# Retention, sample states, head norms and row mixing of layer 0 as steps between the spans of eight projection chunks

## The diff under test

The two gate projections, the state load, retention, sample states, norm and mixing become one stage, `project_and_retain`. Its TensorE queue has 24 slots, three spans of eight chunks (four of the swish gate, four of the Gelu gate), and behind each span one step: in slots 0 to 8 the nine blocks of the retention, the sample block first (`ORDER`); in 9 and 10 the sample states; in 11 to 22 for each head the mean product, the sums of squares and the widening; in 13 to 21 also a block of row mixing. PSUM banks 0 to 2 belong to the spans, which are now taken one by one; banks 3 to 7 to the steps.

The sums of squares are written by four products of 272 columns into four groups of 32 partitions, so root and reciprocal work on 272 columns; four products from 32 rows each (`widen`) spread the inverse over all partitions again. The gain is multiplied by 4 for that. The sample states' products read 32 of 64 rows each, and only four of eight sequences are spread. Scaling the rows of `VB` is done block by block (`scale_rows`). The row statistics run beside the rotary projection, the state load is issued there, and VectorE clears the rest of the state tiles, which now lie in `OT`. GpSimd splits weights and applies the gates; the outputs of the retention go to `R`, from which the output projection reads its first four tiles.

```diff
-    SAMPLE_STATE = view(Hf, 4 * T, NB, 2, 256)
+    SAMPLE_STATE = view(OTf, 4 * T, NB, 2, 256)
...
+    def sum_rows(dve, half):
+        dve.wait_ge(squared.sem, squared.at(half + 1))
+        dve.tensor_reduce(inv[:, GROUPS[half]], V_SQ, AX.X, ALU.add).then_inc(var.sem, 1)
+
+    def invert_rows(dve):
+        dve.memset(SAMPLE_STATE[0:64, :, :, 128:256], 0.0)
+        dve.memset(SAMPLE_STATE[64:128, :, :, 0:128], 0.0)
...
-    run(g.project, ws[0][0], HHL, KT, 4, To(R, 0, times=INV, rotate=(g.ROT, COS, SIN, OT[:, 0, :])), then=ws[2])
-    run(g.project, ws[2][0], HHL, KT, 4, To(OT, 0, func=ACT.Silu, times=INV), then=ws[3], meanwhile=Meanwhile([center_rows, scale_rows, gain_rows], root_rows))
...
-    run(g.project, ws[3][0], HHL, KT, 4, To(OT, 4, func=ACT.Gelu, times=INV), then=out)
...
+    CHUNKS = 8
+
+    def pick_gates(c, s, i):
+        return g.chunk(w_in, KT, (8 if c < 4 else 12) + c % 4), KT
...
+    run(g.project, ws[0][0], HHL, KT, 4, To(R, 0, times=INV, rotate=(g.ROT, COS, SIN, OT[:, 0, :])), then=(pick_gates, CHUNKS), loads=states,
+        meanwhile=Meanwhile([center_rows, lambda dve: sum_rows(dve, 0), lambda dve: sum_rows(dve, 1), invert_rows], root_rows))
...
+                for c in range(2, 7):
+                    fetch(c)
+                sp.wait_ge(a_taken.sem, a_taken.at(9))
+                sp.wait_ge(s_ready.sem, s_ready.at(9))
+                sp.dma_start(WT, io["mlp_wT"].rearrange("g s t -> s g t")).then_inc(tabled.sem, 16)
...
+                fetch(7)
+                for c in range(2):
+                    sp.wait_ge(w_split.sem, w_split.at(CHUNKS - 1 + c))
+                    sp.dma_start(g.slot(g.WRAW[c], KT), out_w[0](c, c, 0)[0]).then_inc(w_loaded[c].sem, 16)
...
+                for c in range(1, 6):
+                    split(c)
+                gate(0)
+                split(6)
+                gate(1)
+                split(7)
+                gate(2)
+                pool.wait_ge(w_loaded[0].sem, w_loaded[0].at(16 * (CHUNKS // 2 + 1)))
+                pool.wait_ge(full.sem, full.at(CHUNKS - 1))
+                g.halve(nc.gpsimd, 0, KT)
+                pool.wait_ge(mix_taken.sem, mix_taken.at(9))
+                for q in range(2):
+                    pool.wait_ge(activated.sem, activated.at(4 + q + 1))
+                    nc.gpsimd.tensor_tensor(OT[:, 4 + q, :], OT[:, 4 + q, :], U[q], ALU.mult)
+                gate(3)
...
+                def project_span(c, n):
+                    a, m = SPANS[n]
+                    hi, lo = g.slot(g.WHI[c % 2], KT), g.slot(g.WLO[c % 2], KT)
+                    if n == 0:
+                        pe.wait_ge(w_split.sem, w_split.at(c + 1))
+                    if c and n < 2:
+                        pe.wait_ge(span_free.sem, span_free.at(2 * c - 1 + n))
+                    if c and n == 2:
+                        pe.wait_ge(free.sem, free.at(c))
+                    for k in range(KT):
+                        last = g.pass_of(pe, PS[:, n, 0:m], (hi[:, k, :], lo[:, k, :]), (g.HH[:, k, a:a + m], g.HL[:, k, a:a + m]), k, KT)
+                    last.then_inc((span_full if n < 2 else full).sem, 1)
...
+                    for c in range(2):
+                        for r in range(2):
+                            last = pe.matmul(PS[:, 3 + 2 * r + c, :], KD_S[32 * r:32 * r + 32, pr * P:(pr + 1) * P],
+                                             VBD[pr][32 * r:32 * r + 32, 2 * c:2 * c + 2, :].rearrange("p a b -> p (a b)"), start=True, stop=True)
+                    last.then_inc(made.sem, 1)
+
...
+                    for n, (a, m) in enumerate(SPANS):
+                        last = pe.matmul(PS[:, 3 + n, 0:m], g.CENTER, R[:, h, a:a + m], start=True, stop=True)
+                    last.then_inc(meaned.sem, 1)
...
+                def sum_squares(h):
+                    pe.wait_ge(squared.sem, squared.at(h + 1))
+                    if h:
+                        pe.wait_ge(mix_taken.sem, mix_taken.at(3 * h - 1))
+                    for i in range(4):
+                        last = pe.matmul(PS[32 * i:32 * i + 32, 6, 0:272], g.ONES128[:, 0:32], SQ[:, 272 * i:272 * i + 272], start=True, stop=True)
+                    last.then_inc(summed.sem, 1)
+
+                def widen(h):
+                    pe.wait_ge(inverted.sem, inverted.at(h + 1))
+                    if h:
+                        pe.wait_ge(mix_taken.sem, mix_taken.at(3 * h))
+                    for i, b in enumerate((3, 4, 5, 7)):
+                        last = pe.matmul(PS[:, b, 0:272], g.ONES128[32 * i:32 * i + 32, :], RT[32 * i:32 * i + 32, :], start=True, stop=True)
+                    last.then_inc(widened.sem, 1)
...
+                scores(0)
+                for s in range(3 * CHUNKS):
+                    project_span(s // 3, s % 3)
+                    if s < 9:
+                        if s:
+                            keys_values(s)
+                        outputs(s)
+                        if s < 8:
+                            scores(s + 1)
+                    elif s < 11:
+                        sample_keys_values(s - 9)
+                    elif s < 23:
+                        (subtract_mean, sum_squares, widen)[(s - 11) % 3]((s - 11) // 3)
+                    if 13 <= s < 22:
+                        mix(s - 13)
...
+                def invert(h):
+                    dve.wait_ge(rooted.sem, rooted.at(h + 1))
+                    dve.reciprocal(RT, RT).then_inc(inverted.sem, 1)
+
+                def scale(h):
...
+                for s in range(3 * CHUNKS):
+                    take(s // 3, s % 3)
+                    if 1 <= s < 9:
+                        advance_state(s - 1)
+                    if s < 8:
+                        operands(s + 1)
+                    if s == 8:
+                        spread_values(0)
+                        spread_values(1)
+                    if s in (9, 10):
+                        sample_states(s - 9)
+                    if s == 9:
+                        dve.tensor_tensor(g.CENTER, IDENT, g.ONES128, ALU.subtract).then_inc(centering.sem, 1)
+                    if s == 11:
+                        causal_weights()
+                    if 11 <= s < 23 and (s - 11) % 3 == 1:
+                        invert((s - 11) // 3)
+                    if 11 <= s < 23 and (s - 11) % 3 == 2:
+                        scale((s - 11) // 3)
+                    if 13 <= s < 22:
+                        take_mixed(s - 13)
+                    if 11 <= s < 20:
+                        scale_rows(s - 11)
+                    if s >= 22:
+                        gate_mixed(s - 20)
...
+                for s in range(3 * CHUNKS):
+                    if s < 9:
+                        take_output(s)
+                    elif 11 <= s < 23 and (s - 11) % 3 < 2:
+                        (keep_and_square, root)[(s - 11) % 3]((s - 11) // 3)
+                    if s % 3 == 2:
+                        activate(s // 3)
...
-    run(retention)
-    run(new_sample_states)
-    run(g.tile_norm, [H[:, h, :] for h in range(4)], [OT[:, h, :] for h in range(4)], g.ONES128[:, :], [COL[:, h:h + 1] for h in range(4)],
...
-    run(g.project, out[0], HHL, KT, 8, To(residual=True, squares=True), then=g.columns(io["mem_w_kv"][0], KT, 8), lead=Lead([OT[:, t, :] for t in range(KT)], reload=io["xT"]),
+    run(project_and_retain)
+
+    run(g.project, out_w[0], HHL, KT, 8, To(residual=True, squares=True), then=g.columns(io["mem_w_kv"][0], KT, 8), lead=Lead([R[:, h, :] for h in range(HEADS)] + [OT[:, 4 + i, :] for i in range(4)], reload=io["xT"]),
```

370 lines of the change are left out of this document (212 added, 158 removed).

## What the kernel has to compute

```python
qa, ka, va, ga, ub, vb = _split(h @ w_in, EVEN_SIZES)       # 256, 256, 512, 512, 512, 512 columns
qa = _rope(qa, pos); ka = _rope(ka, pos) * (DK_A ** -0.5)
def step(S, inp):                                           # chunks of 128 tokens, 4 heads
    qc, kc, vc = inp
    a = jnp.einsum('bhnd,bhmd->bhnm', qc, kc) * dmask
    o = jnp.einsum('bhnm,bhmv->bhnv', a, vc) + jnp.einsum('bhnd,bhdv->bhnv', qc * q_dec, S)
    S = c_dec * S + jnp.einsum('bhmd,bhmv->bhdv', kc * k_dec, vc)
    return S, o
o_a = silu(ga) * _layer_norm(o_a, ret_gn_g)                 # per head, over 128 values
u = gelu(ub)
v_rows = _layer_norm(gelu(vb), mlp_norm_g)                  # per group of 128 values
o_b = u * (einsum('gts,bnsgd->bntgd', tril(w_s), v_rows) + b_s)
y = concatenate([o_a, o_b]) @ w_out
```

## Baseline

| stage of layer 0 | from, to (us) | TensorE busy | granted clock |
|---|---|---|---|
| gate chunks (`ws[2]`, `ws[3]`) | 201.1 to 304.9 | 99.70 of 103.84 | 0.95 |
| load of sample states | 304.9 to 319.8 | 0.00 of 14.86 | 0.57 |
| retention, prompt blocks | 319.8 to 352.2 | 32.10 of 32.40 | 0.93 |
| retention, sample block; sample states | 352.2 to 391.5 | 28.73 of 39.30 | 0.53 |
| head norm and row mixing | 391.5 to 463.5 | 33.10 of 72.00 | 0.71 |

### Profiler output for the unedited kernel

One profiled execution on the slowest core, in us unless ns is written; L12 is line 12 of the kernel. 1 busy time (PEld: TensorE's weight loads), 2 busy tenths in 40 slices (PEclk: granted clock), 3 DMA queues, 4 the chain that ended last, 5 costly groups with the idle time before them and its releaser, 6 DMA issues. The chain is left out here.

```text
span 3262.1 us, 43872 instructions
## 1 busy us (share of the span) xinstructions
PE 3026.4 (93%) x18151; PEld 2886.2 (88%) x18151; DVE 1566.7 (48%) x1881; ACT 538.7 (17%) x863; POOL 1033.1 (32%) x514
## 2 busy tenths in 40 slices
PE   7997859989999999999999996788999999999999
PEld 6987549879999999999899985478889999999999
DVE  4052463456634616435445456754357625526343
ACT  3111111252000000000211022532252000000000
POOL 3333033213434444333331122023113444334442
PEclk9998779999999999999998998899999999999999
DMA  3111121321111111111311111022311111111112
GB/s 121 46 33 39 25 81 41 96 100 51 44 41 51 36 49 45 40 50 33 101 51 34 34 42 44 15 94 59 120 56 54 41 44 45 42 49 43 40 49 80
DMA packets 274641, 175.92 MB, mean 54 GB/s; under 512 B 15390, under 2 KB 261534, under 8 KB 274526
## 3 DMA queue, kind: packets, MB, share of 16 engines
q1 hardware_dynamic: 265502, 169.83, 17.2%
q10 hardware_dynamic: 9024, 4.46, 0.5%
HBM read 158.00 MB, written 16.27 MB: 53 GB/s over the span
## 5 line engine op out<-in xcount | busy, mean ns | idle before, releaser
L327 PE MATMUL psum<-moving_hi,w_hi 128*128 128x384 f32 (+1 forms) x3888 | 1289.6, 332 | 58.0 <-DVE moving_lo L384 17.7
L328 PE MATMUL psum<-moving_lo,w_hi 128*128 128x384 f32 (+1 forms) x3888 | 1278.1, 329 | 0.0
L329 PE MATMUL psum<-moving_hi,w_lo 128*128 128x384 f32 (+1 forms) x3888 | 1278.1, 329 | 0.0
L289 POOL TENSOR_TENSOR w_hi<-w_raw,one 128x1024 fp32r<-128x1024 f32 (+2 forms) x236 | 406.8, 1724 | 2014.3 <-PE psum L329 1586.2
L327 PEld LDWEIGHTS psum<-moving_hi,w_hi 128*128 128x128 f32 x3888 | 738.9, 190 | 68.2 <-issue 54.2
L328 PEld LDWEIGHTS psum<-moving_lo,w_hi 128*128 128x128 f32 x3888 | 739.2, 190 | 1.9 <-issue 1.9
L329 PEld LDWEIGHTS psum<-moving_hi,w_lo 128*128 128x128 f32 x3888 | 738.3, 190 | 0.0
L294 POOL TENSOR_TENSOR w_lo<-w_raw,w_hi 128x1024 fp32r<-128x1024 f32 (+2 forms) x236 | 577.0, 2445 | 18.5
L368 DVE TENSOR_TENSOR residual<-psum,residual 128x768 f32 x192 | 130.1, 719 | 491.0 <-PE psum L329 490.3
L327 PE MATMUL psum<-hidden_hi,w_hi 128*128 128x384 f32 (+1 forms) x1056 | 344.6, 326 | 3.2 <-DVE hidden_lo L1907 3.2
L329 PE MATMUL psum<-hidden_hi,w_lo 128*128 128x384 f32 (+1 forms) x1056 | 345.1, 327 | 0.0
(11 more groups left out here) (330 smaller groups left out, 2799.9 us busy)
## 6 DMA issues: line engine op xcount, KB each, us to landing
w_raw<-in_ffn_w_gate SPq DMA_DIRECT2D x44, 512.0 KB, 3.8
w_raw<-in_ffn_w_up SPq DMA_DIRECT2D x44, 512.0 KB, 3.8
w_raw<-in_ffn_w_down SPq DMA_DIRECT2D x48, 384.0 KB, 3.3
w_raw<-in_od_w_in SPq DMA_DIRECT2D x22, 512.0 KB, 3.8
w_raw<-in_ev_w_in SPq DMA_DIRECT2D x20, 512.0 KB, 3.9
w_raw<-in_mem_w_kv SPq DMA_DIRECT2D x16, 512.0 KB, 3.7
work_h<-in_cache_mem_kT SPq DMA_DIRECT2D x4, 2048.0 KB, 8.8
work_h<-in_cache_mem_v SPq DMA_DIRECT2D x4, 2048.0 KB, 13.2
```

Of the source, the lines that this page charges most:

```text
L289: nc.gpsimd.tensor_tensor(hi, raw, ONE.to_broadcast([P, kt * P]), ALU.mult).then_inc(own.sem, 1)
L327: pe.matmul(out, sh, mh, start=(k == 0), stop=False)
L328: pe.matmul(out, sh, ml, start=False, stop=False)
L329: return pe.matmul(out, sl, mh, start=False, stop=(k == kt - 1))
```

## Timing with the edit

New time over old: 0.9754, so faster.

| | before | after |
|---|---|---|
| median of the runs | 3261.71 us (4 runs, 3260.0 to 3266.77) | **3181.03 us** (4 runs, 3178.76 to 3184.2) |
| ratio to before | | 0.9754, 95 % interval 0.9738 to 0.9769 |
| profiled execution, its span, granted clock | 3263.89 us, 3262.1 us, 0.960 | 3180.23 us, 3178.4 us, 0.972 |

The time falls by 80.7 us; 3187 was forecast, with 3167 to 3220 as range. The two profiled executions are 83.7 us apart, against 73.8 in the forecast's sum.

A forecast was written before the change was run, and what follows sets the result against it. Chunks and retention were TensorE-bound, the rest chains through other engines or a load. Terms 4.0 + 180.3 + 4 + 0.3 gave 188.6 against 262.4 us, 73.8 less: 3187.1 us, range 3167 to 3220.

The forecast's parts named there:

- the likeliest case: Whole kernel: chains hidden behind TensorE's spans, 73.8 us less, 3187.1 us; chance 0.78.
- the chains are not hidden: Interleaved stage: each of 24 slots waits for its step, 1.3 us a slot, 31 us, giving 3218; chance 0.13.
- the clock: Interleaved stage: clock falls between spans and stays at its lower level, +129 less 5.8 us, 3310; chance 0.05.
- late load or stores: Mixing tables ahead of slot 11, or chunk 7, come late: one wait up to 15 us, 3202; chance 0.04.
- widening, four heads: Norm: four products from 32 rows each, 1.5 us a head, 6.0 in all (2.0 to 8.0).
- sample block: Retention of sample positions behind the first span: 36 products on 8 columns, 14.7 us (9.0 to 16.5).
- slow part of the first span, and of the one behind the sample block: Low clock at the start and again after the sample block: 2.9 us each, the second 1 to 6.
- sample states: Eight products of 512 columns, pairs on different array rows: 5 us, between 3.7 and 7.5 in sequence.
- switches between steps: TensorE's queue outside the blocks: some 45 switches at 0.1 us, 4.5 us (0 to 12).
- squares: Norm: four products writing 32 partitions each, 0.5 us a head, 2.0 in all; 8.0 in sequence.
- clears and small reciprocal ahead of the rotation: VectorE ahead of the fourth rotation: two clears of 1.8 us and a 0.4 us reciprocal, +4.0 us (3 to 6).
- The check of the covers: Interleaved stage: whether VectorE's and ScalarE's legs fit behind TensorE's spans; every leg 1.5 us or more shorter than its cover.

The follow-up runs named there:

- the kernel with the order undone: Changed kernel, same steps, only their order in the interleaved stage undone (spans in two runs, retention and norm steps together): 3243.73 us, ratio 0.9946, stretch +55.7 us.
- the experiment in one row group: Changed kernel with a head's four widening products reading the same 32 rows instead of four different groups: 3192.23 us, ratio 0.9790, stretch +5.1 us.

## Review

### Why the prediction was right, and where its sum was off

The forecast was the likeliest case, and its mechanism held: TensorE's queue without a wait from first to last span, every chain covered. **Rival "the chains are not hidden"**: no wait. **Rival "the clock"**: 0.95 in the mean from 208.49 to 377.10, the half clock lasts some 16 of 168.6 us; the rule of the Trainium skill that the forecast weighed, TensorE: Matmul & The Clock Gate, section "A second HAM failure mode: psum-queue depth-cycling", would have TensorE lose its clock to brief pauses between groups of products. Here there were no pauses to lose it to, so the changed kernel does not try that rule; the kernel with the order undone does, and agrees with it in part: pauses of 1.6 us in each block, and a clock between 0.50 and 0.90 over the first three blocks and into the fourth, but 1.00 from 294.5 to 311 with the same pauses. The forecast held the retention pass of the earlier trace rows against the rule as "short steps with waits"; with 32.1 us busy of 32.4 it had hardly a wait, so it could not speak to it. And 4.13 for 2.26 us is 1.83 times, not 1.85; the rival's price is then some 3 us less. **Rival "late load or stores"**: no wait; the price of the load alone, had it not been hidden, is 7.2 us, half of the 14.9 the forecast named.

The sum was 10.7 us too high from the last take to the next stage (198.0 against 187.3). Term by term, from the rows above and the same timeline:

| term of the forecast | forecast, us | measured, us |
|---|---|---|
| TensorE's first product behind the rotation | 0.9 | 0.6 |
| widening, four heads | 6.0 | 2.7 |
| sample block | 14.7 | 12.7 |
| slow part of the first span, and of the one behind the sample block | 2.9 + 2.9 | 1.8 + 1.8 |
| sample states | 5 | 3.8 |
| switches between steps | 4.5 | 3.4 |
| means | 8.0 | 7.1 |
| retention blocks | 28.4 | 27.6 |
| squares | 2.0 | 2.4 |
| mixing | 8.3 | 8.0 |
| scores of the first two blocks | 1.9 | 2.4 |
| clears and small reciprocal ahead of the rotation | 4.0 | 5.1 |
| tail with hand-over | 4.3 | 3.6 |

The **widening** is the largest miss. The nearest row was taken, products of 64 rows in two groups; with 32 rows in four groups all four run side by side, and the experiment in one row group shows that it is this (2.03 us a head against 0.67). The forecast's low bound, 2.0, was the better reading, because the squares, which it had priced by four groups of output partitions, have the same form turned round. **Sample block and slow spans**: the clock fell after two heads, not one, and each rise cost its span 1.8 us (6.01 and 6.05 in place of 4.2), not 2.9. The **clears** were dearer by their hand-overs: 0.48 and 0.47 us stand ahead of them on VectorE. Of the sample block's 36 products, which the forecast called products on 8 columns, four have 64; that changes no term. Most terms were priced too dear, three or four too cheap.

The forecast replaced the whole stretch by TensorE's own work and so did not need to say which part of the change gains what. The order experiment divides it: about 31 of the 84.6 us are the spans between the steps, about 54 are there without them. Of these 54 the load was tried alone, in the changed kernel (7.2 us when taken back), and the row groups of the widening (5.1). The shorter reciprocal (6.95 to 1.85 us a head), the packed squares and sample states and the borders between stages that are gone must be the rest, which is argued from the rows and not tried alone.

The check of the covers was right. The forecast wrote that each leg is "1.5 us or more shorter than its cover"; the squares are done 1.8 us before TensorE takes them in the first head, and the reciprocal has 1.9 us to spare there and 2.4 to 2.6 in the others. A load of ScalarE's table (1.28 us), which the forecast had left out, stands ahead of each root, but mostly runs beside the sums (330.45 to 331.73, the sums end at 331.36) and delays the root by some 0.4 us.

### What to carry to other kernels

When TensorE waits for other engines in several short stages and another stage is all TensorE work, cut the latter into spans and put one step of the chains behind each: the worth is the waits plus the time at the low clock that they may cause, and the test is whether each leg is shorter than its span. Such a wait can cost more than its length: here one of 3.2 us in every head cost 5.3. A kernel with the order undone is not the kernel before: read it stage by stage before its loss is called the worth of the order, for the steps may have given up a lead that they had. Small products should be spread between large ones and laid on different row groups, and a gain of a few us in one place is to be checked in the total, where it can be lost again.

### What was not expected of the hardware

A later stage that no edit touches differs by 4.1 us between these kernels, by when the granted clock rose after an idle stretch; another differs by 3.3 us between two executions of one program.

VectorE's products of two tensors stretch while GpSimd works on two tensors as well. The same product (L1323), beside GpSimd's split of the weights and alone:

```profile
324.08 2.37 DVE L1323 TENSOR_TENSOR work_r<-work_r,constants 128x512 f32<-128x512 f32 x1
...
329.29 0.69 DVE L1323 TENSOR_TENSOR work_r<-work_r,constants 128x512 f32<-128x512 f32 x1
...
324.00 1.89 POOL L289 TENSOR_TENSOR w_hi<-w_raw,one 128x1024 fp32r<-128x1024 f32 x1 [0.51 <-PE psum L329]
```

The first starts 0.08 us behind GpSimd's 1.89 us and ends 0.56 us after it, near its own 0.69; it looks as if it waits for GpSimd's to end. The Trainium skill says so (SBUF — State Buffer, section "Summary: rules for kernel authors": when VectorE reads two inputs from SBUF while GpSimd's operation reads SBUF, the second to begin is held until the first is done), and these rows agree. In the interleaved stage it is covered, but it makes VectorE's load there larger than its own work.
